# Second mixer's convolutions: an earlier request for weight slices, and three pieces of work moved in the engines' orders

**Trace summary.** One profiled execution on the slowest core, in us unless ns is written; L12 is line 12 of the kernel. 1 busy time (PEld: TensorE's weight loads), 2 busy tenths in 40 slices (PEclk: granted clock), 3 DMA queues, 4 the chain that ended last, 5 costly groups with the idle time before them and its releaser, 6 DMA issues.

```text
span 4235.5 us, 49877 instructions
## 1 busy us (share of the span) xinstructions
PE 4016.1 (95%) x19447; PEld 3109.3 (73%) x19447; DVE 2028.2 (48%) x2301; ACT 1324.8 (31%) x2004; POOL 1508.9 (36%) x889
## 2 busy tenths in 40 slices
PE   7999999899989889799999999989999899999998
PEld 5777874568777764678788888876666588888886
DVE  4264755766777664841633143224454653323322
ACT  3224540323222112321422232234554633223222
POOL 1535750222112010122444444434444534444443
PEclk8999999999999999999999999999999899999999
DMA  6110024422122133831233333330000033333333
GB/s 236 41 35 20 1 93 157 149 97 88 70 73 76 70 128 108 195 110 59 90 98 95 100 95 98 100 114 21 26 26 21 16 129 94 94 99 99 95 99 104
DMA packets 119062, 372.95 MB, mean 88 GB/s; under 512 B 18036, under 2 KB 33695, under 8 KB 115120
## 3 DMA queue, kind: packets, MB, share of 16 engines
q1 hardware_dynamic: 97808, 292.19, 22.3%
q0 software_dynamic: 13008, 60.30, 4.0%
q10 hardware_dynamic: 8080, 18.15, 1.2%
HBM read 330.18 MB, written 38.06 MB: 87 GB/s over the span
## 4 chain that ended last, share of the span: by engine, by line
PE 65%; issue 15%; POOL 8%; DVE 7%; ACT 2%; DMA 2%; SPq 1%; POOLq 0%; ACTq 0%; DVEq 0%
PE banks L279 22%; PE banks L3293 6%; POOL w_parts L264 6%; PE banks L700 5%; PE banks L1379 4%; PE banks L1790 4%; PE banks L1274 3%; PE banks L294 3%; PE banks L1015 2%; PE banks L1002 2%; PE banks L3367 2%; PE banks L3396 2%; PE banks L3383 1%; PE banks L1821 1%; DMA w_ring<-in_weights 1%
## 5 line engine op out<-in xcount | busy, mean ns | idle before, releaser
L264 POOL TENSOR_TENSOR w_parts<-w_ring,w_parts 128x1024 fp32r<-128x1024 f32 x344 | 842.7, 2451 | 1091.3 <-ACT w_parts L257 1089.1
L279 PE MATMUL banks<-x_high,w_parts 128*128 128x512 f32 x2944 | 912.7, 390 | 0.0
L257 ACT ACTIVATE w_parts<-w_ring 128x1024 fp32r<-128x1024 f32 x344 | 364.6, 1060 | 1281.6 <-PE banks L279 1273.8
L279 PEld LDWEIGHTS banks<-x_high,w_parts 128*128 128x128 f32 x2944 | 552.9, 188 | 117.0 <-issue 2.3
L279 PE MATMUL banks<-x_low,w_parts 128*128 128x512 f32 x1472 | 573.0, 389 | 0.0
L279 PE MATMUL banks<-hidden_high,w_parts 128*128 128x512 f32 x1600 | 481.9, 391 | 6.0 <-POOL w_parts L264 6.0
L3501 DVE TENSOR_TENSOR_SCAN arena<-arena,flags 128x128 f32<-128x128 f32 (+3 forms) x192 | 248.5, 1306 | 251.2 <-ACT arena L3442 249.2
L279 PEld LDWEIGHTS banks<-hidden_high,w_parts 128*128 128x128 f32 x1600 | 301.7, 189 | 70.7 <-POOL w_parts L264 6.8
L3182 DVE TENSOR_TENSOR hidden_high<-banks,gate_temps 128x512 f32 (+1 forms) x88 | 60.9, 692 | 573.2 <-PE banks L279 573.0
L279 PEld LDWEIGHTS banks<-x_low,w_parts 128*128 128x128 f32 x1472 | 276.5, 188 | 59.1 <-issue 1.9
L1379 PE MATMUL banks<-parts_b,w_ring_low 128*128 128x512 f32 x896 | 301.0, 403 | 12.5 <-DVE resid_low L397 7.6
(11 more groups left out here) (487 smaller groups left out, 6775.9 us busy)
## 6 DMA issues: line engine op xcount, KB each, us to landing
w_ring<-in_weights SPq DMA_DIRECT2D x480, 512.0 KB, 3.6
arena<-in_hy_dft SPq DMA_DIRECT2D x11, 1536.0 KB, 6.1
s_cl<-arena POOLq DMA_DIRECT2D x4, 1152.0 KB, 5.4
resid<-in_xT ACTq DMA_DIRECT2D x2, 2048.0 KB, 25.8
arena<-in_ev_w_out ACTq DMA_DIRECT2D x8, 512.0 KB, 4.8
resid<-in_xT POOLq DMA_DIRECT2D x2, 2048.0 KB, 12.7
arena<-in_fn_seq POOLq DMA_DIRECT2D x2, 2048.0 KB, 17.2
resid_spill<-resid POOLq DMA_DIRECT2D x1, 4096.0 KB, 13.6
```

What stands on the lines that cost most here:

```text
L257: nc.scalar.activation(WP[:, g % 2, 0, :], WR[:, (g % RING) * TILE:(g % RING + 1) * TILE], ACT.Identity).then_inc(w_hi, 1)
L264: nc.gpsimd.tensor_tensor(WP[:, g % 2, 1, :], WR[:, (g % RING) * TILE:(g % RING + 1) * TILE], WP[:, g % 2, 0, :].bitcast(F32), ALU.subtrac ...
L279: mm = nc.tensor.matmul(PS[:, bank + h // H, :], w[a][:, k % KB, :], srcs[b][:, k, at + h:at + h + H], start=(first and i + q == 0), stop= ...
```

**Timings so far.**

| what | value |
|---|---|
| time, median of three runs | 4242.09 us |
| profiled execution: its own time, its span | 4237.29 us, 4235.5 us |
| TensorE matmul busy over the span | 4016.1 us (95%) |
| VectorE / GpSimd / ScalarE busy | 2028.2 / 1508.9 / 1324.8 us |
| 880 to 1600 us (mostly the Hyena stage): matmul busy | 651.38 us of 720 |
| the same stretch: VectorE / ScalarE / GpSimd busy | 492.49 / 183.47 / 130.48 us |
| the same stretch: granted TensorE clock | 0.96 |

**Computes.**

```python
def hyena_filters(L, w1, b1, w2, b2, w3, freq):
    ...
    hdn = jnp.sin(fr * (hdn @ w2 + b2))
    h = (hdn @ w3).reshape(L, HY_ORDER, 2, HY_WIDTH)
    decay = jnp.exp(-t * jnp.abs(deltas))
    h = h * decay[:, None, None, :]
    h = h / (jnp.sum(jnp.abs(h), axis=(0, 2), keepdims=True) + EPS)
    ...

def hyena_mixer(u, conv_w, conv_b, w1, b1, w2, b2, w3, freq, skip):
    uc = short_conv3(u, conv_w, conv_b)
    v, x1, x2 = jnp.split(uc, HY_ORDER + 1, axis=-1)
    k = hyena_filters(L, w1, b1, w2, b2, w3, freq)
    z = v
    for o, gate_o in enumerate((x1, x2)):
        z = gate_o * (fft_long_conv(z, k[:, o]) + skip[o] * z)
    return z
```

**Patch.** Five moves, all in the Hyena stage except the first line. (1) The GpSimd request for a slice of the filters' last weight matrix (`w3`, one per round) comes one round earlier, right after the low part of the slice before it is made; slice 1 is asked for at the end of the Fourier stage. (2) ScalarE makes the first two decays of the next filter before the `tokens` copy of the second tile instead of after it (for round 0 the place is the same). (3) In odd rounds the third tile is turned after the fourth tile instead of inside it (after its fifth of eight blocks). (4) The first round's sums come before the third tile on TensorE instead of after it. (5) On VectorE the first round's `scale` comes before the convolution of the third tile, and that convolution comes between the first and second filter unit.

```diff
@@ Fourier.pool
             Hyena.w3_low(g, 0)
+            Hyena.w3(g, 1)
             g.wait_ge(pre_kept, 48 + 64)
@@ Hyena.pool
             for n in range(5):
-                Hyena.w3(g, n + 1)
                 if n % 2:
                     Hyena.rows(g, n // 2 + 1)
                 Hyena.w3_low(g, n + 1)
+                if n < 4:
+                    Hyena.w3(g, n + 2)
@@ Hyena.pe
             tile(v1, between=lambda k: turned(v0) if k == 5 else None)
+            sums(0)
             tile(x0, between=lambda k: turned(v1) if k == 5 else None)
-            sums(0)
             for u in range(6):
                 filter_unit(0, u)
...
                 if at[3]:
-                    tile(at[3], between=lambda k: turned(at[2]) if k == 4 and n % 2 else None)
+                    tile(at[3])
+                    if n % 2:
+                        turned(at[2])
                 sums(n + 1)
@@ Hyena.act
             def filters(n):
-                decay(n, 0)
-                decay(n, 1)
                 for tb in range(8):
...
             v0, v1, x0, x1 = HY_FIRST
+            decay(0, 0)
+            decay(0, 1)
             filters(0)
...
                 weights_after(at[1])
+                decay(n + 1, 0)
+                decay(n + 1, 1)
                 tokens(at[1])
                 filters(n + 1)
@@ Hyena.dve
             conv(v1)
-            conv(x0)
             scale(0)
             for u in range(6):
                 filter_unit(0, u)
+                if u == 0:
+                    conv(x0)
```

**Estimate beforehand.** TensorE was taken to set the Hyena stage's pace, so gain comes from its waits and the slow matmuls after them. Terms of about 41 us, less 8 given back, left 33: 4209 us, 8 times in 10 between 4198 and 4224.

**Effect.** Run time went down by 0.98%.

The kernel after takes 4200.88 us (median of four runs, 4199.39 to 4204.85), the kernel before 4243.25 us beside it (4240.22 to 4245.75). The ratio is 0.9902, with a 95% interval of 0.9885 to 0.9919: faster by 42 us, where 33 were forecast.

The account below looks back on a forecast made before the run.

Parts of the forecast that it names:

- The slices: Entering Hyena rounds two and four: earlier requests save 7.5 us of wait each time plus slow matmuls, together 19 us.
- The decays: Filter steps of the Hyena stage: early decays remove five waits, 4.6 us, and about 4 us of slow matmuls.
- The turn: Odd rounds: turning the third tile after the fourth removes most of 8.2 us of waits and about 2.5 us of slow matmuls.
- The first sums: Round zero: sums ahead of the third tile take scale off the path, saving 3.4 us.
- The 8 us set aside: Given back from the 41 us sum, because waits on VectorE's spectrum, 17.8 us, stay and may grow.
- The rival: VectorE's spectrum chain sets a round's length, inverses wait for what others gave back: 4237 us; chance of within 0.2%: 0.06.

**Why the prediction was right, and which term was off.**

**The main cause** is that waits of TensorE were taken out of the Hyena stage: 30.1 us of idle time and, net, 10.2 us of matmuls that had run at a lower granted clock, together the 40.3 us by which the stage became shorter. The largest piece is the weight slices: 19.7 us of the 40.3, in the stretches from the filter units of rounds one and three to the next tile. Behind the odd rounds' second inverses 17.6 us went (decays and turn), in the even rounds 2.3 (decays) and ahead of round zero 3.2 (first sums); 2.6 us were lost again, 1.2 at the inverses and 1.4 at the last round's spectra. The work is the same: 2808 matmuls before and after. The time fell from 4243.25 to 4200.88 us; the forecast was 4209, between 4198 and 4224.

**The slices: right, in size too.** The step was that ScalarE, standing 12.46 us for a weight slice, held up the copies behind it, that this cost TensorE 8.7 us entering rounds two and four, that about 1.2 us of each wait would remain, and that the whole was worth 19 us. What remained was 0.92 us, and with the early requests as the only change the kernel fell from 4242.27 to 4223.02 us, by 19. The reason given was sharpened by a second run: with the requests as late as ever, and only ScalarE's work on the slice moved behind the copies, the time was 4223.29 us. The lateness of the slice was harmless in itself; the place of the instruction that waits for it, in an in-order list, was what cost.

**The decays: right.** The forecast was 8.6 us: five waits of the filter steps (the matmuls that make the next round's raw filter), 4.6 us together, and 4 us of slow matmuls. With the decays put back late the kernel took 4208.65 us, 7.8 more, but within the spread of the runs; the trace of that kernel gives 6.7 us in the two odd rounds (each a wait of 1.76 us, with up to as much again in slow matmuls) and 2.4 us in the three even ones, 9.1 together.

**The turn: right.** Of the 8.2 us of waits and 2.5 us of slow matmuls most was to go. That tile's turn (its transposition into token order) had stood inside the fourth tile; with it put back there a wait of 3.22 us returned in round one, the odd rounds grew by 10.0 us together, and the kernel took 4211.93 us, 11 more.

**The first sums: not shown to last.** The wait of 3.4 us was to vanish, with the first round's sums ahead of the third tile. In the kernel after 1.1 us of waits at the first filter units remained, on VectorE's work there, and the stretch from the start of the stage to round zero's first tile fell from 94.7 to 91.5 us. But three other kernels were run with the sums ahead. With the turn put back that stretch took 92.5 us, with the decays late 95.4, and with the slices late 95.1; each had a wait of 1.4 to 1.6 us at the first turn that the kernel after did not have, and the last two one of 1.9 us at the first filter units. So the gain was there in two kernels of four. This part was not run alone, and why the first turn waits in some kernels stays open.

**The 8 us set aside were the term that was mis-sized; it measured about 1.** They were held back because VectorE's spectrum chain would make the inverses wait for what the other waits gave back. That shift did happen: entering rounds two and four the first inverse now waits 2.79 and 2.83 us where it had not waited at all, because VectorE's chain, in which one operation was stretched by 2.4 us beside GpSimd's work, ends later than TensorE's tile. But the second inverse, which had waited 2.95 and 2.98 us on the same chain, now waits 0.35 us and then not at all, and its matmuls no longer run slow. The second inverses of rounds two and four, first in the kernel before, then in the kernel after:

```profile
1237.28 8.61 PE L1821 MATMUL banks<-arena 128*128 128x256 f32 x32 [2.95 <-DVE arena L2094]
1468.71 8.86 PE L1821 MATMUL banks<-arena 128*128 128x256 f32 x32 [2.98 <-DVE arena L2094]
...
1221.57 7.17 PE L1823 MATMUL banks<-arena 128*128 128x256 f32 x32 [0.35 <-DVE arena L2100]
1432.91 7.07 PE L1823 MATMUL banks<-arena 128*128 128x256 f32 x32
```

All the inverses' waits together were 22.8 us before and 22.9 after. From the start of the first tile of these two rounds to the start of the second inverse the kernel after takes 2.1 us more (33.04, then 33.47 us in round two; 33.02, then 34.67 in round four, where the first inverse's 32 matmuls took 8.83 us behind the new wait, against 7.1 elsewhere). Counted to the end of the second inverse, the two stretches together are 1.1 us shorter (82.8, then 81.7 us). Over all six rounds these stretches took 241.0 us before and 242.2 after, 1.2 us more, and 240.2 to 243.5 in the other three kernels with early slices. Without the 8 us the forecast's own sum was 41 us, against 42.4 measured in the medians and 40.3 in the stage.

**The rival fell.** It said that VectorE's spectrum chain, and not TensorE's waits, sets the length of a round, so that the time would be 4237 us. Then the inverses' waits would have grown by what the z units (the signal's spectra) no longer wait. Their sum stayed, in the kernel after and also with the early slices alone (23.0 us). The chain is close, though: from 1179.95 us to the first inverse of round two at 1202.18 VectorE has no gap left, so a further gain on TensorE's side of that stretch would be met by this wait. That was not tried.

**What to carry to other kernels.**

In an in-order engine, look at what stands behind a wait, not only at what waits: work that nobody needs for another 30 us, placed in front of copies that are needed now, cost 19 us here, and by the medians asking for its data earlier and moving it back gave the same (4223.02 and 4223.29 us, from 4242.27). Price a wait of TensorE with the matmuls behind it, which may run slower for a while: the two waits of 1.76 us cost 3.7 and 2.9 us. Give such a price as a range, for the same wait did not always bring slow matmuls. Before holding something back for a second bottleneck, add up all its waits in a stretch: two waits on the same chain can be one debt, and moving it from one to the other cost about 1 us here, not 8.

**What the runs showed of the hardware.**

**A VectorE operation was stretched by two GpSimd operations in a row.** Entering round two of the kernel after, an addition of 128x512 with both inputs in SBUF took 3.06 us at 1182.45; its median over 24 is 0.69 us. GpSimd worked from 1181.37 to 1183.74 and from 1183.69 to 1184.96, and the addition ended 0.5 us behind the second, so it did not get in between the two. The same happened entering rounds two and four of all four kernels with early slices: eight times 3.05 to 3.07 us. In the run that made the slice's high part behind the copies, the second GpSimd operation came later; the same addition then met one GpSimd operation (from 1191.15 to 1193.51) and took 1.85 us. In the run with the turn put back, the convolution's second operation took 3.25 us beside a GpSimd operation of 2.43 (from 1143.13 us), where the one before it, most of it ahead of GpSimd's, took 1.28. The stretched additions of 128x512 ended 0.55 us behind GpSimd's end and that operation of 128x1024 1.08 us, less than they take alone. Additions that read the PSUM banks took 0.67 us while the first GpSimd operation ran. The Trainium skill, page "SBUF — State Buffer", section "Who interferes with whom", states that a VectorE instruction with two SBUF inputs contends with a GpSimd instruction that reads SBUF, and that the order of issue decides which of two contending instructions blocks. The rows with one GpSimd operation agree: it had started first, and the VectorE operation ended behind it. The second GpSimd operation of a pair does not fit: by the profile it started 1.2 us after the addition (1183.69 against 1182.45 us), and the addition still ended behind it.

**Short waits lowered TensorE's clock, but not each one.** Behind the wait of 1.76 us in the run with late decays, matmuls of 512 columns started 0.43 us apart for a while and then 0.23 or 0.24 us: the lower and the higher of its two levels, 1.2 and 2.4 GHz. Behind the wait of 0.92 us entering round two, 32 matmuls took 7.17 us; behind 8.68 us they took 8.94. In between, the length of the wait did not decide: in one execution, with the early slices alone, two waits of 2.80 us stood in front of the first inverses of rounds two and four, and their 32 matmuls took 8.83 and 7.14 us. The Trainium skill, page "TensorE: Matmul & The Clock Gate", section "What's actually happening", says that the gate knows only these two states, and the two spacings in this trace fit that. Of the 40.3 us by which the stage became shorter, 10.2 were of this kind, net of the slow matmuls that are new in the kernel after.
